# Beta and alpha projection of the delta branch: sixteen 16-column products regrouped into four 32-column tiles of TensorE

### What is the reference?

```python
h = rmsnorm(x, mix_norm_g[layer])
proj = h @ w_in[layer]
...
y_moba = moba_attention(mq, mk, mv) @ w_up_moba[layer]
dn_b = proj[..., OFF_DN_BETA:OFF_DN_ALPHA]      # 8 columns
dn_a = proj[..., OFF_DN_ALPHA:OFF_DN_Z]         # 8 columns
beta = jax.nn.sigmoid(b_raw)
g = -jnp.exp(a_log) * jax.nn.softplus(a_raw + dt_bias)
```

### What was edited?

The 16 weight columns are padded with zeros to 32 (`BA`), so the weights of one feature tile take 32 columns of `wsmall`. Product i writes to the column tile i % 4, that is PSUM partitions 32 (i % 4) to 32 (i % 4) + 31, so there are four partial sums. The products are issued four at a time in steps 0, 2 and 4 of the second pair; none are issued in the other steps, and the last four come after the attention. ScalarE copies all 128 partitions. The products that turn the result take all 128 partitions as contraction, against a 128 x 16 selection matrix (one where p % 32 equals the column), which adds the four partial sums. The constants grow by 16 columns and `wsmall` by 128.

```diff
 def beta_alpha(i):
-    k, part = i // 2, (h_lo, h_hi)[i % 2]
-    return mm(ps[0:16, 2, :], wsmall[:, 2 * P + k * 16:2 * P + (k + 1) * 16], part[:, k, :].bitcast(F32),
-              start=(i == 0), stop=(i == 2 * KT - 1))
+    k, part, g = i // 2, (h_lo, h_hi)[i % 2], i % 4
+    return mm(ps[g * BA:(g + 1) * BA, 2, :], wsmall[:, 2 * P + k * BA:2 * P + (k + 1) * BA],
+              part[:, k, :].bitcast(F32), start=(i < 4), stop=(i >= 2 * KT - 4))
...
                         if pair == MOBA_PAIRS - 1 and 0 <= i < len(STEPS):
-                            beta_alpha(2 * i)
-                            if i < len(STEPS) - 1:
-                                beta_alpha(2 * i + 1)
+                            if i % 2 == 0 and i < len(STEPS) - 2:
+                                for g in range(4):
+                                    beta_alpha(2 * i + g)
...
-                beta_alpha(2 * KT - 1).then_inc(to_act, 1)
+                for g in range(4):
+                    last = beta_alpha(2 * KT - 4 + g)
+                last.then_inc(to_act, 1)
                 pe.wait_ge(act_pe, 1).then_inc(act_pe, -1)
                 for n in range(NC):
                     for h in range(2):
-                        last = mm(ps[h * CH:(h + 1) * CH, 3, n * 16:(n + 1) * 16], baT[0:16, cs(n)], ident[0:16, 0:16],
+                        last = mm(ps[h * CH:(h + 1) * CH, 3, n * 16:(n + 1) * 16], baT[:, cs(n)], C[:, C_SEL:C_SEL + 16],
                                   start=True, stop=True)
...
-                fn(baT[0:16, :], ps[0:16, 2, :], ACT.Copy, act_pe)
+                fn(baT, ps[:, 2, :], ACT.Copy, act_pe)
...
+    c[:, C_SEL:C_SEL + 16] = p % BA == np.arange(16)[None, :]
```

More of the change, by code:

```diff
@@ L76 @@
 C_JLT = C_JNUM + NQ + 1
-NCST = C_JLT + NQ * NQ
+C_SEL = C_JLT + NQ * NQ
+BA = 32
+NCST = C_SEL + 16
 def constants():
@@ L142, in program @@
         vecs = sb("vecs", [P, NV])
-        NSM = 2 * P + KT * 16 + KT * NE
+        NSM = 2 * P + KT * BA + KT * NE
         wsmall = sb("wsmall", [P, NSM])
@@ L812, in _ @@
                     for k in range(KT):
-                        c = 2 * P + KT * 16 + k * NE
+                        c = 2 * P + KT * BA + k * NE
                         last = mm(ps[:, 4 + t, 0:NE], hF[:, k, t * P:(t + 1) * P], wsmall[:, c:c + NE],
@@ L1661 @@
     vec = np.zeros((DEPTH, P, NV), np.float32)
-    small = np.zeros((DEPTH, P, 2 * P + KT * 16 + KT * NE), np.float32)
+    small = np.zeros((DEPTH, P, 2 * P + KT * BA + KT * NE), np.float32)
     for l in range(DEPTH):
@@ L1687 @@
             small[l, r, c:c + HD] = a["pool_w"][l, b]
-        small[l, :, 2 * P:2 * P + KT * 16] = by_partition(a["w_in"][l][:, 2560:2576]).reshape(P, KT * 16)
-        small[l, :, 2 * P + KT * 16:] = by_partition(a["moe_router"][0]).reshape(P, KT * NE)
+        ba = small[l, :, 2 * P:2 * P + KT * BA].reshape(P, KT, BA)
+        ba[:, :, 0:16] = by_partition(a["w_in"][l][:, 2560:2576])
+        small[l, :, 2 * P + KT * BA:] = by_partition(a["moe_router"][0]).reshape(P, KT * NE)
     nc = bacc.Bacc("TRN2", target_bir_lowering=False, num_devices=1)
```

### What did one profiled run look like?

How to read it: one execution, slowest core, us unless ns; L and a number is a source line. 1 busy time by engine, 2 the same in 40 slices (tenths; PEclk the granted TensorE clock), 3 DMA queues, 4 the chain that set the end, 5 groups by cost and what they waited for, 6 DMA issues and landing times. The chain is left out here.

```text
span 3517.3 us, 63930 instructions
## 1 busy us (share of the span) xinstructions
PE 2853.1 (81%) x19368; PEld 2317.4 (66%) x19368; DVE 1307.4 (37%) x2191; ACT 1027.2 (29%) x1659; POOL 850.3 (24%) x496
## 2 busy tenths in 40 slices
PE   4677676988669999767767698866899999999997
PEld 3346465765537777544646576553789888988985
DVE  3336463225321111333646322532343444444344
ACT  2122121223222222212212122322344445444443
POOL 1111010333214444211101043321124323422430
PEclk8789787999779999878868799977799999999998
DMA  2100010221102322110001022110245445444542
GB/s 101 36 22 28 14 38 31 88 85 60 54 30 90 90 91 89 52 36 24 27 13 38 28 88 88 60 48 12 78 144 156 148 133 165 143 138 136 167 144 94
DMA packets 73589, 273.24 MB, mean 78 GB/s; under 512 B 8416, under 2 KB 8672, under 8 KB 72800
## 3 DMA queue, kind: packets, MB, share of 16 engines
q1 hardware_dynamic: 73152, 269.13, 24.7%
q10 hardware_dynamic: 288, 2.10, 0.2%
HBM read 269.10 MB, written 2.10 MB: 77 GB/s over the span
## 5 line engine op out<-in xcount | busy, mean ns | idle before, releaser
L414 POOL TENSOR_TENSOR w_lo<-raw,w_hi 128x1024 fp32r<-128x1024 f32 x228 | 550.8, 2416 | 1884.7 <-POOLq L413 1884.7
L464 PE MATMUL ps<-h_hi,w_lo 128*128 128x512 f32 x1152 | 482.7, 419 | 105.2 <-PEq L471 73.5
L465 PE MATMUL ps<-B_lo,w_hi 128*128 128x256 f32 (+1 forms) x1600 | 480.0, 300 | 0.0
L465 PE MATMUL ps<-h_lo,w_hi 128*128 128x512 f32 x1152 | 468.7, 407 | 0.0
L466 PE MATMUL ps<-h_hi,w_hi 128*128 128x512 f32 x1152 | 468.5, 407 | 0.0
L918 ACT ACTIVATE w_hi<-raw 128x1024 fp32r<-128x1024 f32 (+1 forms) x228 | 241.5, 1060 | 687.2 <-ACTq L917 633.2
L1526 DVE TENSOR_TENSOR w_lo<-raw,w_hi 128x512 fp32r<-128x512 f32 x368 | 279.8, 760 | 392.0 <-DVEq L1525 390.5
L464 PE MATMUL ps<-B_lo,w_lo 128*128 128x256 f32 x1408 | 410.1, 291 | 12.0 <-PEq L482 11.5
L466 PE MATMUL ps<-B_lo,w_hi 128*128 128x256 f32 x1408 | 403.7, 287 | 0.0
L445 POOL TENSOR_TENSOR w_lo<-raw,w_hi 128x512 fp32r<-128x512 f32 x176 | 234.3, 1331 | 653.7 <-POOLq L443 653.7
L464 PEld LDWEIGHTS ps<-h_hi,w_lo 128*128 128x128 f32 x1152 | 228.4, 198 | 193.4 <-issue 146.6
(11 more groups left out here) (326 smaller groups left out, 4048.3 us busy)
## 6 DMA issues: line engine op xcount, KB each, us to landing
raw<-wst SPq DMA_DIRECT2D x500, 512.0 KB, 3.6
X<-x_t SPq DMA_DIRECT2D x1, 2048.0 KB, 13.6
AR<-mem_t ACTq DMA_DIRECT2D x2, 1024.0 KB, 5.2
out_t<-AR SPq DMA_DIRECT2D x1, 2048.0 KB, 6.3
C<-cst SPq DMA_DIRECT2D x1, 1885.5 KB, 8.0
wsmall<-wsm SPq DMA_DIRECT2D x2, 224.0 KB, 2.7
tD<-pos SPq DMA_DIRECT2D x1, 256.0 KB, 9.2
vecs<-vec SPq DMA_DIRECT2D x2, 54.5 KB, 1.7
```

Of the source, the lines that this page charges most:

```text
L414: nc.gpsimd.tensor_tensor(w_lo[:, s, :], raw_of(s, turn), w_hi[:, s, :].bitcast(F32), ALU.subtract).then_inc(pool_own, 1)
L464: mm(acc, wlo, xhi, start=start, stop=False)
L465: mm(acc, whi, xlo, start=False, stop=False)
```

### What were the times without the change?

| | |
|---|---|
| median of 3 executions | 3521.5 us (3518.35 to 3526.51) |
| profiled execution | 3519.2 us, span 3517.3 us |
| TensorE busy | 2853.1 us, 81% of the span |
| VectorE, ScalarE, GpSimd busy | 37%, 29%, 24% |
| granted TensorE clock, 171 to 208 us (second pair of layer 1) | 0.96 |
| granted TensorE clock, 208 to 225 us (after it) | 0.50 |
| granted TensorE clock, 148 to 156 us (late in the first pair) | 0.50 |

### What was predicted before the run?

The chain scores, VectorE, turn, values, next scores was taken to bound the second pair, hiding most products. Products about +2 and clock +2.2 us a layer made about +4.2, +8.5 for two layers: 3530 us, range 3519 to 3542.

### Faster or slower?

About level: a run takes 0.25% more time than it did.

The changed kernel took 3530.65 us, median of 20 executions (3522.38 to 3535.34), against 3521.32 us for the kernel before (20 executions, 3513.31 to 3528.88). The ratio is 1.0025, 95% interval 1.0017 to 1.0034: slower by 9.3 us.

A forecast was written before the change was run, and what follows sets the result against it.

The forecast's parts named there:

- The clock: Second pair's steps 1, 3, 5, 6 lose filler; one or two of seven steps fall to low level, +2.2 us a layer.
- The overlap: Products in four column tiles: only a neighbour's first record overlaps, so four take five record times, 4.5 instead of 1.86 us.
- the last group: After the attention: four products instead of one, 4.5 instead of 1.86 us at the low clock, +2.6 us.
- step 0: In step 0 of the second pair, four products last longer than two, +0.4 us.
- the strongest way to the other side: Four tiles run wholly together and the clock holds: end still 1.86 us, step 7's 0.96 us saved twice, 3519.5 us.
- Step 7: Second pair: the product ahead of step 7's turn lies on the path; removing it saves 0.96 us a layer.
- The rival that the tiles or the padding cost: Rival set in the follow-up runs: tiles, last group or wide turn cost the time, about 3530 us with unread products back.

### Why was the prediction right in its time and wrong in its terms?

**The main cause.** The changed kernel is 9.3 us slower (ratio 1.0025, 1.0017 to 1.0034) because TensorE's granted clock falls, and not because it does more. The products were regrouped inside the second attention pair. It has eight steps, 0 to 7; in each TensorE makes the scores of the next step and then, after a wait for VectorE, turns (transposes) the probabilities. Between the first scores of this pair and the first product that uses the finished beta and alpha, the clock went from 0.84 and 0.86 (layers 1 and 2) to 0.59 and 0.53, with VectorE's work unchanged at 14.88 and 14.87 us. That made the stretches 6.4 and 8.4 us longer. Two runs show it from both sides: with nine unread products a layer put back into the changed kernel it took 3520.41 us (0.9986 of the kernel before), and with nine products a layer left out of the kernel before, this took 3532.6 us (1.0032). What the runs don't show is the whole size: the unread products won back about 14 us by the ratios, while these two stretches became only 5.8 us shorter in one trace and 9.3 us in another.

**The time and the direction** were forecast as 3530 us, slower: it was 3530.65 us. The terms behind that sum fared as follows.

**The clock, right as a mechanism, far too small.** I forecast that one or two steps a layer would fall to the low level, +2.2 us a layer. In layer 2 all six score products issued after step 0's turn ran at the low level (1.2 GHz): 1.65, 2.07, 0.79, 1.22, 1.65 and 2.07 us, against 0.91, 1.12, 0.48, 0.70, 0.91 and 1.12 us before. In layer 1 it was five of the six. From the turn of step 0 to that of step 6 this cost 6.1 us in layer 1 (33.06 against 26.92) and 8.3 us in layer 2 (35.11 against 26.80), and from the last turn to the last products another 1.0 and 1.5 us. A step at the low level was priced at 6.34 us, against 4.88 at the high one, and was measured as 6.34. What I missed is that the clock starts low in step 0 and has to be raised there. Before, two serial products did that: the first took 1.89 us and the second 1.49, and the scores behind them ran at the high level (0.91 us; first fence, layer 2). Four products side by side last 1.9 us in all, TensorE then waits 0.74 us, and the clock stays low (the scores take 1.65 us; second fence):

```profile
1580.68 1.89 PE L576 MATMUL ps<-h_lo,wsmall 128*16 128x512 f32 x2
1582.36 1.49 PE L576 MATMUL ps<-h_hi,wsmall 128*16 128x512 f32 x2
...
1584.04 0.91 PE L589 MATMUL ps<-AR 64*128 64x384 f32 x2
```

```profile
1583.14 1.06 PE L579 MATMUL ps<-h_lo,wsmall 128*32 128x512 f32 x1
...
1585.81 0.45 PE L604 MATMUL ps<-C,AR 128*128 128x128 f32 x1 [0.74 <-PEq L602]
1586.19 1.65 PE L592 MATMUL ps<-AR 64*128 64x384 f32 x2
```

**The overlap, the step that failed.** I took a product's two records to be issued in order, so that four products in four tiles would need five record times, and priced the four products after the attention (the last group) at +2.6 us a layer and step 0 at +0.4. All four first records start within 0.03 us and all four second ones follow together, so four products last as long as one. From its start to the start of the small products that turn its result the last group took 0.38 us less than the single product had in layer 1, and 0.77 us less in layer 2, where it ran at the high level. That gain is the clock's: in the changed kernel with unread products the last group ran at the low level, as the single product had, and took 2.94 us in place of 2.83, so +0.1 us and not +2.6. The turn of step 0 came 0.25 and 0.43 us earlier. The evidence that I used, 46 ns between the records of 64-column products, showed only that some overlap exists. The Trainium skill, "TensorE: Matmul & The Clock Gate", section "Measured speedup vs the span model", gives the span of products in different tiles as one product's time and about 4 ns for each further tile. The trace agrees: the four first records start at 1593.77, 1593.78, 1593.78 and 1593.79 us, and a group takes 1.9 us where one product takes 1.86. Of the strongest way to the other side, 3519.5 us, the first half so came true, that the tiles run wholly together, and the second didn't, that the clock holds.

**Step 7.** Leaving out the product ahead of this step's turn was to save 0.96 us a layer. It saved 0.15, since the step then ran at the low level: its turn takes 1.12 us instead of 0.66.

**Why the sum held.** Clock +7.2 and +9.8 us in the two layers, step 0 -0.25 and -0.43, step 7 -0.15 and -0.14, last group -0.38 and -0.77 make +6.4 and +8.4 us, against +4.2 a layer forecast. The measured difference is 9.3 us and not 14.8, because other parts of the kernel moved the other way: in the two profiled executions by 9.0 us. The changed kernel's profiled execution was 5.7 us below its own median and that of the kernel before 2.1 us below its own, which would put 3.6 of them down to chance. The rest isn't explained. Outside the two stretches the changed kernel's only trace took 3411.5 us, and the two traces of the kernel before 3420.5 and 3417.0 us. All four traces of kernels with column tiles lie at 3411.5 to 3417.0 us there, all four without at 3417.0 to 3420.9 us, so part of the give-back may belong to the version with tiles. That isn't shown, so the closeness of 3530 to 3530.65 is partly luck: a clock term too small, a last group too large, and a give-back that I didn't foresee.

**The rival that the tiles or the padding cost** falls. The kernel with the nine unread products put back keeps tiles, padding and grouping, and took 3520.41 us. With the grouping kept and all products in one 16-column tile the kernel took 3548.35 us (1.008), slower than with four tiles. The four products after the attention then took 5.28 us. Nor is the grouping needed for the loss: with tiles and wide turn kept but two products a step as before, it took 3533.46 us (1.0033), at a clock of 0.59 in layer 1.

### What carries over to other kernels?

Work that fills TensorE's waits can be worth more than its own time: here nine products a layer, most of which ended before the turn's data came, held the clock at the high level, and taking them away cost 7 us by the medians and 11 us by the ratio. Before making such filler shorter, look at the clock in a stretch of the same kernel that already lacks it, and count all steps that would look like that one, the first included. Column tiles are close to a fourfold gain for small outputs on the critical path (1.9 us for four products at the low level, where one alone took 1.86), so they belong where TensorE sets the time and not where it waits.

### What did the runs show of the hardware?

- fp32 products of 32 outputs in four column tiles run together in both records: groups of eight records start as four and four, 0.85 us apart at the low clock, and a group takes 1.9 us where one product alone took 1.86.
- The clock can stay low with TensorE busy most of the time. With two overlapped products a step, TensorE was busy 42.41 of 58.28 us in layer 1's stretch (73%) at a clock of 0.59; before it was busy 34.20 of 49.66 us (69%) at 0.84. Low-level records are longer, so the busy share of a page hides the level: read the clock column beside it.
- The clock is also lost elsewhere, and not in every execution. Near the end of layer 1's feed-forward part TensorE waits 3.15 us in both kernels. Behind this wait its records are at the low level before (first fence) and at the high one in the changed kernel (second fence):

```profile
1365.54 0.76 PE L464 MATMUL ps<-B_hi,w_lo 128*128 128x512 f32 x1 [3.15 <-PEq L792]
1366.10 0.63 PE L465 MATMUL ps<-D_lo,w_hi 128*128 128x512 f32 x1
```

```profile
1371.95 0.47 PE L467 MATMUL ps<-B_hi,w_lo 128*128 128x512 f32 x1 [3.15 <-PEq L797]
1372.26 0.39 PE L468 MATMUL ps<-D_lo,w_hi 128*128 128x512 f32 x1
```

The kernel with the nine unread products put back shows both: the record behind this wait takes 0.77 us in one of its traces and 0.47 us in the other. The part from 1052.72 to 1431.52 us of the kernel before took 378.8 us, the same part of the changed one 374.75 us (1060.38 to 1435.13), a gift of 4 us far from the projection. The second trace of the kernel before took 377.15 us there. Not all of the 4 us need be chance, for the four traces of kernels with column tiles took 373.5 to 375.7 us there and the four without 377.2 to 378.9 us; why, no run shows. Single traces of this kernel therefore can't be compared to better than some us.
